# Ordering the matmuls of a weight slab: rounded-weight products first, remainder products last

## The diff under test

Within a slab and an output tile, all matmuls with `w_hi` as the moving operand (with the stationary operand's hi and lo part) come first, over all blocks of rows, and then all those with `w_lo`. The wait at the slab's start is for `w_hi`; the wait for `w_lo` stands between the two groups (where several tiles use one slab, in the first of them). The number and the shapes of the matmuls are the same, and the slab is handed back after its last matmul, as before. The same is done in four places: the experts, the projections by tile, the projections by pairs of tiles, and the input projection.

```diff
-            def products(q, bank, st_hi, st_lo, k0, nk, n0, first, last):
+            def products(q, bank, st_hi, st_lo, k0, nk, n0, first, last, lo_at=None):
                 for kk in range(nk):
-                    for st, wt in ((st_hi, w_hi), (st_hi, w_lo), (st_lo, w_hi)):
-                        mm = nc.tensor.matmul(bank[:, :], st[:, k0 + kk, :], e_moving(wt, q, kk, n0),
-                                              start=(first and kk == 0 and wt is w_hi and st is st_hi), stop=(last and kk == nk - 1 and st is st_lo))
+                    for st in (st_hi, st_lo):
+                        nc.tensor.matmul(bank[:, :], st[:, k0 + kk, :], e_moving(w_hi, q, kk, n0), start=(first and kk == 0 and st is st_hi), stop=False)
+                if lo_at:
+                    pe.wait_ge(*lo_at)
+                for kk in range(nk):
+                    mm = nc.tensor.matmul(bank[:, :], st_hi[:, k0 + kk, :], e_moving(w_lo, q, kk, n0), start=False, stop=(last and kk == nk - 1))
                 return mm
...
-                    pe.wait_ge(*e_split_at("e_lo", q, item))
+                    pe.wait_ge(*e_split_at("e_hi", q, item - 1))
...
-                    products(q, acc[part // 2], hg_hi, hg_lo, 4 * kh, 4, 0, kh == 0, kh == 1).then_inc(*sig("e_used").did(q))
+                    products(q, acc[part // 2], hg_hi, hg_lo, 4 * kh, 4, 0, kh == 0, kh == 1, e_split_at("e_lo", q, item)).then_inc(*sig("e_used").did(q))
...
-                        mm = products(q, acc[2 + n], eT_hi, eT_lo, 2 * d, 2, n * 512, d == 0, d == DOWN_SLABS - 1)
+                        mm = products(q, acc[2 + n], eT_hi, eT_lo, 2 * d, 2, n * 512, d == 0, d == DOWN_SLABS - 1, None if n else e_split_at("e_lo", q, item))
...
+            def tile_products(bank, st_hi, st_lo, k0, nk, t, hi, lo, a, bb, first, last, lo_at):
+
+                for kk in range(nk):
+                    for st in (st_hi, st_lo):
+                        nc.tensor.matmul(bank[:, 0:bb - a], st[:, k0 + kk, t * P:(t + 1) * P], hi[:, kk, a:bb], start=(first and kk == 0 and st is st_hi), stop=False)
+                if lo_at:
+                    pe.wait_ge(*lo_at)
+                for kk in range(nk):
+                    mm = nc.tensor.matmul(bank[:, 0:bb - a], st_hi[:, k0 + kk, t * P:(t + 1) * P], lo[:, kk, a:bb], start=False, stop=(last and kk == nk - 1))
+                return mm
...
-                    pe.wait_ge(*lo_split.at(i))
+                    pe.wait_ge(*hi_split.at(i))
...
-                        for kk in range(nk):
-                            k = k_firsts[s] + kk
-                            for st, wt in ((stat_hi, hi), (stat_hi, lo), (stat_lo, hi)):
-                                mm = nc.tensor.matmul(acc[t][:, 0:bb - a], st[:, k, t * P:(t + 1) * P], wt[:, kk, a:bb],
-                                                      start=(s == 0 and kk == 0 and st is stat_hi and wt is hi),
-                                                      stop=(last_s and kk == nk - 1 and st is stat_lo))
+                        mm = tile_products(acc[t], stat_hi, stat_lo, k_firsts[s], nk, t, hi, lo, a, bb, s == 0, last_s, lo_split.at(i) if t == tiles[0] else None)
```

More of the change, by code:

```diff
@@ L885, in project_pairs @@
                                 pe.wait_ge(*bank_free[t])
[L886 to L891, removed]
+                            mm = tile_products(acc[t], stat_hi, stat_lo, k_firsts[s], nk, t, hi, lo, 0, 512, s == 0, last_s, lo_split.at(i) if pair == 0 and t == tiles[0] else None)
                             if last_s:
@@ L1103, in _ @@
                     hi, lo = view(w_hi, i, 4, c1 - c0), view(w_lo, i, 4, c1 - c0)
-                    pe.wait_ge(*lo_split.at(i))
+                    pe.wait_ge(*hi_split.at(i))
                     if kh == 0:
                         pe.wait_ge(*bank_free[t])
[L1107 to L1110, removed]
+                    mm = tile_products(acc[t], hT_hi, hT_lo, 4 * kh, 4, t, hi, lo, a, bb, kh == 0, kh == 1, lo_split.at(i))
                     if kh:
```

## The computation

```python
pl = split_columns(h @ w_in[l])
pc = split_columns(hc @ w_in[l])
...
def swiglu(h, w_gate, w_up, w_down):
    return (jax.nn.silu(h @ w_gate) * (h @ w_up)) @ w_down

def moe_swiglu(h, router, w_gate, w_up, w_down):
    ...
    for e in range(N_EXPERTS):
        out = out + gates[:, e:e + 1] * swiglu(t, w_gate[e], w_up[e], w_down[e])
```

## The kernel as it stood

| | |
|---|---|
| median of 3 runs | 1938.48 us |
| profiled execution, its own time | 1937.98 us |
| its span, first to last instruction | 1936.2 us |
| TensorE matmul busy (PE) | 1840.6 us (95%), 9214 instructions |
| VectorE busy (DVE) | 1241.2 us (64%) |
| ScalarE busy (ACT) | 1017.1 us (53%) |
| mean granted TensorE clock | 0.978 of full speed |
| expert stage | about 1117 to 1921 us of the span |
| remainder of the expert slabs, line 1934 (DVE) | 602.9 us in 288 instructions |
| rounding of the expert slabs, line 1449 (ACT) | 506.4 us in 288 instructions |
| chain of waits that ended last | PE 83%, DVE 6%, issue 5%, ACT 4%, DMA 1% |

### Profiler output for the unedited kernel

One profiled execution on the slowest core, in us unless ns is written; L12 is line 12 of the kernel. 1 busy time (PEld: TensorE's weight loads), 2 busy tenths in 40 slices (PEclk: granted clock), 3 DMA queues, 4 the chain that ended last, 5 costly groups with the idle time before them and its releaser, 6 DMA issues.

```text
span 1936.2 us, 25923 instructions
## 1 busy us (share of the span) xinstructions
PE 1840.6 (95%) x9214; PEld 1479.0 (76%) x9214; DVE 1241.2 (64%) x1454; ACT 1017.1 (53%) x1175; POOL 97.0 (5%) x148
## 2 busy tenths in 40 slices
PE   5999998899999999989998899999999999999997
PEld 3888845678888888877846778787878788888886
DVE  2654456553334333653565588888989898989897
ACT  3633345443222222452345377777777777777775
POOL 0254000000000000023100000000000000000000
PEclk9999999999999999999998899999999999999999
DMA  8321166413223222331274389999999999999997
GB/s 308 124 66 57 44 221 227 140 45 108 87 87 109 85 101 77 91 110 53 79 239 145 119 274 355 344 357 336 353 333 366 323 357 339 359 329 350 341 354 271
DMA packets 213130, 409.76 MB, mean 212 GB/s; under 512 B 13760, under 2 KB 62016, under 8 KB 213056
## 3 DMA queue, kind: packets, MB, share of 16 engines
q1 hardware_dynamic: 213056, 408.76, 61.0%
HBM read 407.66 MB, written 1.05 MB: 211 GB/s over the span
## 4 chain that ended last, share of the span: by engine, by line
PE 83%; DVE 6%; issue 5%; ACT 4%; DMA 1%; POOL 1%; SPq 0%; ACTq 0%; DVEq 0%; PEldq 0%
PE acc L781 33%; PE acc L862 18%; PE acc L1109 9%; PE acc L889 2%; PE tmp L911 2%; PE acc L923 2%; PE tmp L1057 2%; PE acc L1228 2%; PE acc L987 1%; PE acc L911 1%; PE acc L1009 1%; ACT w_hi L416 1%; DVE w_lo L1934 1%; PE tmp L775 1%; PE acc L751 1%
## 5 line engine op out<-in xcount | busy, mean ns | idle before, releaser
L1934 DVE TENSOR_TENSOR w_lo<-e_raw,w_hi 128x2048 fp32r<-128x2048 f32 (+1 forms) x288 | 602.9, 2111 | 97.3 <-ACT w_hi L1449 95.4
L1449 ACT ACTIVATE w_hi<-e_raw 128x2048 fp32r<-128x2048 f32 (+1 forms) x288 | 506.4, 1772 | 157.6 <-PE acc L781 157.5
L781 PE MATMUL acc<-w_hi,hg_hi 128*128 128x512 f32 x704 | 282.8, 402 | 10.0 <-DVE w_lo L1934 9.0
L781 PE MATMUL acc<-w_hi,hg_lo 128*128 128x512 f32 x704 | 275.7, 392 | 0.0
L781 PE MATMUL acc<-w_lo,hg_hi 128*128 128x512 f32 x704 | 275.4, 391 | 0.0
L419 DVE TENSOR_TENSOR w_lo<-raw,w_hi 128x2048 fp32r<-128x2048 f32 (+2 forms) x68 | 152.8, 2263 | 135.3 <-ACT w_hi L416 135.2
L416 ACT ACTIVATE w_hi<-raw 128x2048 fp32r<-128x2048 f32 (+2 forms) x68 | 125.5, 1869 | 83.3 <-PE acc L862 62.5
L781 PEld LDWEIGHTS acc<-w_hi,hg_hi 128*128 128x128 f32 x704 | 132.7, 189 | 46.2 <-DVE w_lo L1934 19.3
L781 PEld LDWEIGHTS acc<-w_hi,hg_lo 128*128 128x128 f32 x704 | 132.7, 188 | 28.9
L781 PEld LDWEIGHTS acc<-w_lo,hg_hi 128*128 128x128 f32 x704 | 133.0, 189 | 25.7
L862 PE MATMUL acc<-w_hi,hT_hi 128*128 128x512 f32 x368 | 144.8, 393 | 6.7 <-DVE hT_lo L2388 6.7
(11 more groups left out here) (343 smaller groups left out, 2982.3 us busy)
## 6 DMA issues: line engine op xcount, KB each, us to landing
e_raw<-moe_w_gate SPq DMA_DIRECT2D x183, 512.0 KB, 5.2
e_raw<-moe_w_up SPq DMA_DIRECT2D x180, 512.0 KB, 5.0
e_raw<-moe_w_down SPq DMA_DIRECT2D x176, 512.0 KB, 6.1
raw<-w_mod SPq DMA_DIRECT2D x96, 512.0 KB, 4.9
raw<-w_in SPq DMA_DIRECT2D x44, 512.0 KB, 4.7
raw<-ffn_w_gate SPq DMA_DIRECT2D x22, 512.0 KB, 4.0
raw<-ffn_w_up SPq DMA_DIRECT2D x22, 512.0 KB, 5.1
raw<-ffn_w_down SPq DMA_DIRECT2D x20, 512.0 KB, 5.0
```

The source lines that it names most:

```text
L781: mm = nc.tensor.matmul(bank[:, :], st[:, k0 + kk, :], e_moving(wt, q, kk, n0), start=(first and kk == 0 and wt is w_hi and st is st_hi), ...
L1449: ins = nc.scalar.activation(hi, src, ACT.Copy)
L1934: ins = tt(lo, src, hi.bitcast(F32), ALU.subtract)
```

## Measured

Run time stayed within half a per cent, down by 0.38%.

The changed kernel takes 1932.81 us (median of 13 runs, 1928.57 to 1935.19); the kernel before, timed beside it, takes 1939.48 us (13 runs). The ratio is 0.9962 with a 95% interval of 0.9953 to 0.9971: faster by 0.38%, about 7 us (5.6 to 9.1). That is under half of the 16 us that were forecast.

What follows compares the result with a forecast made beforehand. TensorE was taken to bound the expert stage; 14 us there plus 3 us outside make 17 us, with 2 us put at reappearing as other waits, giving 1923 us, range 1917 to 1933 us.

Steps and rivals of the forecast that it cites:

- TensorE bounds the expert stage: Expert stage, where the change mostly acts: in 100 us TensorE is busy 98.93 us and VectorE 88.10.
- A stall costs 0.63 us and not the 0.38 that is booked, 15 us in all: Experts: 24 remainder waits, booked at 9.0 us, really cost about 0.63 us each, 15 us together; later need gives 1.8 us grace.
- VectorE has caught up after them, so I expect nearly all of it back: Experts: three stalls in a row cost 1.9 us, about what the grace covers; after them VectorE keeps up, gaining 14 us.
- Some gain may reappear as a wait for ScalarE or the activations, which I put at 2 us: Whole kernel: of the 17 us gained, 2 us may return as TensorE waits for ScalarE or the activations.
- 3 us from outside the experts: Outside the experts: two longer remainder waits, 4.5 and 2.2 us, give back 3 us together.
- DMA may limit the gain: Expert stage: share already 0.97 at 346 GB/s, 353 GB/s needed; if transfers can't follow, time stays nearer 1932 us.
- The clock may fall with a TensorE without pauses: Expert stage's 800 us: granted clock 0.97 instead of 1.00 costs 24 us, giving about 1947 us; chance of slower 0.03.

## Afterwards

### Why the prediction was wrong

The main cause of the measured outcome: TensorE's waits for the weights' remainders at the first slabs of each expert item did go, and they were worth about 14 us; but VectorE was still behind when TensorE came to the next thing it needs from it, the product of gate and up (`e_tok`). TensorE then waited 1.07 us for that in each of the eight items, 8.6 us, and an item gained only 0.72 us (100.33 to 99.61), 5.8 us over eight. With that product moved ahead of one split in VectorE's program the wait went, an item took 98.63 us and the kernel 1924.98 us instead of 1932.81. The same move in the kernel before gave no gain clear of noise (0.9993, 0.9984 to 1.0002; an item stayed at 100.33 us).

- *TensorE bounds the expert stage.* Right for most of an item. For slabs 1 to 4 it was wrong: there VectorE's chain is the bound. From the remainder of slab 1 to `e_tok` it takes 14.19 us before and after the change. VectorE's 88% of busy time is an average; within this stretch it is idle once only, for 0.62 us before the remainder of slab 4, where it waits for ScalarE. The lag itself begins just before the stretch: there VectorE is idle for 1.57 us until ScalarE has rounded slab 1, and ScalarE loads an activation table for 1.28 us (from 1217.93 us in the kernel before) ahead of that rounding. No run took this load away, so what it costs isn't shown.
- *A stall costs 0.63 us and not the 0.38 that is booked, 15 us in all.* Right in size. With TensorE's new order and VectorE's product moved forward an item takes 98.63 us, against 100.33 before: 1.70 us, or 13.6 us over eight items, out of 1.9 and 15. The mechanism, a grace of eight matmuls before the remainder is needed, is also right: the 24 waits for the remainder (9.0 us) became one of 0.4 us.
- *"VectorE has caught up after them, so I expect nearly all of it back."* This is the step that failed. It took nearly the whole 15 us, 14, as gained. The prediction looked at when each remainder is needed, and left out the transposes of the hidden activations that stand behind slab 4 in TensorE's program. They need `e_tok`, which VectorE made after the remainders of slabs 4 and 5. In the kernel before, TensorE came 0.8 us after `e_tok` was done, so 0.8 us was all that could be gained per item; 0.72 was. The term of 14 us became 5.8 (0.72 us, eight items). The Trainium skill, page "PSUM — Partial Sum Buffer", section "Engine vs sequencer instructions", calls the queues of VectorE and ScalarE strict first in, first out; the trace agrees, as `e_tok` started at 1231.46 right behind the splits of slabs 4 and 5, though its inputs had been complete since TensorE ended slab 3 at 1227.62, and TensorE had stood waiting for it alone since 1231.13.
- *Some gain may reappear as a wait for ScalarE or the activations, which I put at 2 us.* The right idea with the wrong size, and no reason was given for it: it was a wait for VectorE's product, 1.07 us an item, 8.6 us.
- *3 us from outside the experts.* With the new order outside alone the gain was 1.7 us (0.9991, 0.9982 to 1.0000), which isn't clear of noise. Single traces can't size it either: the first matmul of the experts starts at 1114.1, 1114.2 and 1118.3 us in the three traces with the new order outside, and at 1117.1, 1117.2 and 1119.2 us in the three with the old one. Of the two waits that the prediction named, the one of 2.2 us became 0.3 us, but the next wait, for `h_row`, grew from 0.9 to 2.7 us. The one of 4.5 us gave back 1.0 us by the work done early; how much more came with it hung on the clock, which the prediction had not thought of there (below).
- *DMA may limit the gain.* It did not: the rate went up to 352 GB/s with both changes, and no wait of ScalarE for the experts' raw weights appeared.
- *The clock may fall with a TensorE without pauses.* It did not: the granted clock was 1.00 in the changed kernel in every 50 us from 1120 to 1870 us, and with the product moved forward too it was 1.00 in a stretch in which PE was busy 100.00 of 100 us.

### What to carry to other kernels

When a consumer's need is moved later to hide a producer's lag, the gain ends at the next thing that it takes from the same producer. Follow the producer's queue in order from the stall on, and compare each item's end with the moment at which the consumer comes to it: the gain can't be more than the smallest distance, whatever was removed before it. A producer whose chain of work has the same length before and after is the bound there, however small the waits look; then its own order has to change with the consumer's.

A difference of 1 to 3 us between two single traces is weak evidence when the granted clock differs in the same place: look at the same place in every trace that shares the code.

### What the runs showed of the hardware

A gap of TensorE can be worth more than its length, when the clock falls behind it; but the same gaps did not always bring the clock down. The place is the input projection of layer 1. Timeline of the kernel before (start us, us, instruction [idle before, releaser]):

```profile
840.30 0.58 PE L1109 MATMUL acc<-w_hi,hT_hi 128*128 128x256 f32 x1 [4.54 <-DVE w_lo L419]
...
844.73 0.41 PE L1109 MATMUL acc<-w_hi,hT_lo 128*128 128x256 f32 x1
844.95 0.41 PE L1109 MATMUL acc<-w_hi,hT_hi 128*128 128x256 f32 x1
...
851.28 0.28 PE L1109 MATMUL acc<-w_lo,hT_hi 128*128 128x256 f32 x1
851.40 0.28 PE L1109 MATMUL acc<-w_hi,hT_lo 128*128 128x256 f32 x1
```

After an idle time of 4.54 us the matmuls of 256 columns start 0.213 us apart for 24 matmuls; a few microseconds later the same shape starts every 0.12 us. The window of the first stretch (stretch, us, busy us of PE, PEld, DVE, ACT, POOL, granted clock, DMA share, GB/s):

```profile
840.30:845.00 4.70, 4.70 (x22) 4.70 (x23) 4.70 (x6) 3.51 (x3) 2.27 (x1) 0.50 0.57 181
```

The granted clock was 0.50 there, the lower of the two levels (1.2 GHz), and 2.2 us were lost (24 times 0.093). The Trainium skill, page "TensorE: Matmul & The Clock Gate", section "Wait — 56ns, not 53.3ns?", gives the distance of matmuls at the lower level as the columns over 1.2 GHz; an estimate from it is 0.213 us for 256 columns, and the trace agrees with 0.213.

In the changed kernel the same wait is cut in two by the eight matmuls that need only the rounded weights:

```profile
836.74 0.39 PE L849 MATMUL acc<-w_hi,hT_hi 128*128 128x256 f32 x1 [1.47 <-ACT w_hi L416]
...
839.81 0.74 PE L853 MATMUL acc<-w_lo,hT_hi 128*128 128x256 f32 x4 [1.85 <-DVE w_lo L419]
840.39 0.28 PE L849 MATMUL acc<-w_hi,hT_hi 128*128 128x256 f32 x1
```

Its window right behind:

```profile
839.80:842.00 2.20, 2.19 (x17) 2.19 (x18) 2.20 (x4) 2.20 (x3) 0.00 (x0) 1.00 0.49 86
```

The clock was 1.00 there. That is not the merit of the cut wait alone. The kernel that also has VectorE's product moved forward in the experts has the same code and the same two waits here, and its clock was 0.50:

```profile
840.50 1.22 PE L853 MATMUL acc<-w_lo,hT_hi 128*128 128x256 f32 x4 [1.85 <-DVE w_lo L419]
```

Its window:

```profile
840.50:842.70 2.20, 2.20 (x10) 2.20 (x11) 2.20 (x4) 2.20 (x3) 0.00 (x0) 0.50 0.43 97
```

In the kernel with the new order outside the experts alone, again with waits of 1.47 and 1.85 us, it fell on the way:

```profile
838.02:842.00 3.98, 3.98 (x20) 3.69 (x21) 3.98 (x5) 3.52 (x3) 1.55 (x1) 0.67 0.66 209
```

The time from the remainder before this place to the one behind it shows what each part is worth. With the old order it is 15.10, 15.08 and 14.95 us in three traces, each with a clock of 0.50 behind the gap of 4.5 us. With the new order it is 14.07 us with the clock at 0.50, 13.26 us where it fell on the way, and 11.70 us (849.19 - 837.49) in the changed kernel, where it stayed at 1.00. So the order alone gives 1.0 us, which is the work done early (eight matmuls at 0.12 us), and a clock that stays up gives up to 2.4 us more. What decides whether it stays up is open; no run shows it.
